# Sample columns that ride with the prompt columns in groups of 512, 264 and 264

## The diff under test

The sample columns become columns 1024 to 1039 of hT. Where the sample goes along, hT is cut into three groups of columns, 0 to 511, 512 to 775 and 776 to 1039, and each goes through the matmul, the activation and the product as one; products that fall into different targets are cut into pieces. In the gating, the sample's small products (by u, and by the weight and bias of the spatial gate) go to POOL. Without the sample, the groups are the two halves as before.

```diff
--- before.py
+++ after.py
@@ -362,8 +362,8 @@
 
     xs = alloc([128, TPS, D], F32)
     xs_s = alloc([NS, D], F32)
-    hT = alloc([128, 8, 2 * HTOK], BF16)
-    hTs = alloc([128, 8, NS], BF16)
+    hT = alloc([128, 8, 2 * HTOK + 2 * NS], BF16)
+    hTs = hT[:, :, 2 * HTOK:2 * HTOK + NS]
     gS = alloc([128, 16, NS], BF16)
     gTfS = alloc([128, NFF, NS], BF16)
     ogTS = alloc([128, 8, NS], BF16)
@@ -685,7 +685,7 @@
             self.np_, self.x, self.h, self.name = np_, x, h, name
 
     tiles = [Tile(128, xs[:, t, :], hT[:, :, t * 128:(t + 1) * 128], t) for t in range(TPS)]
-    stile = Tile(NS, xs_s[:, :], hTs[:, :, :], "s")
+    stile = Tile(NS, xs_s[:, :], hTs, "s")
     def small(kind, np_, a, b, shape=None):
 
         return part(Res(kind), np_, a, b, shape)
@@ -747,6 +747,22 @@
             out.insert(4, (stile, Res("ps"), (0, 1)))
         tail = [(T, Res("ps", 2)) for T in tiles[-last:]]
         return out + [(T, b, (0,)) for T, b in tail] + [(T, b, (1,)) for T, b in tail]
+
+    def groups_of(withs):
+
+
+        if not withs:
+            return [(0, HTOK), (HTOK, 2 * HTOK)]
+        mid = HTOK + (HTOK + NS) // 2
+        return [(0, HTOK), (HTOK, mid), (mid, 2 * HTOK + NS)]
+
+    def pieces(lo, hi):
+
+        out = []
+        for r, (a, b) in enumerate(((0, HTOK), (HTOK, 2 * HTOK), (2 * HTOK, 2 * HTOK + NS))):
+            if max(lo, a) < min(hi, b):
+                out.append((r, max(lo, a) - a, min(hi, b) - max(lo, a), max(lo, a) - lo))
+        return out
 
     filler = [None]
 
@@ -783,8 +799,8 @@
                     t3 = part(tr_, np_, 0, 512, 256)
                     gs = slice(q * 2, q * 2 + 2)
                     m3 = mixs[:, qs].rearrange("p (g c) -> p g c", c=256)
-                    tt(m3, t3, w00[:, gs].unsqueeze(2).to_broadcast([NS, 2, 256]), ALU.mult)
-                    tt(m3, m3, b00[:, gs].unsqueeze(2).to_broadcast([NS, 2, 256]), ALU.add)
+                    tt(m3, t3, w00[:, gs].unsqueeze(2).to_broadcast([NS, 2, 256]), ALU.mult, eng=POOL)
+                    tt(m3, m3, b00[:, gs].unsqueeze(2).to_broadcast([NS, 2, 256]), ALU.add, eng=POOL)
         if full is not None and i % 2:
             act(full, full, AF.Identity, scale=c(10, np_), bias=c(11, np_))
         elif full is not None:
@@ -839,21 +855,19 @@
                     pb = Res("ps")
                     mms([(PV(pb, 128, 128, k * 128), [(vg[r][:, cc, k * 128:(k + 1) * 128], wsT[:, cc // 2, :])], True,
                           True, False) for k in range(4)])
-                    ub = Res("ps")
-                    mm(PV(ub), [(W[:, kc, ci * 128:(ci + 1) * 128], hT[:, kc, r * 512:(r + 1) * 512]) for kc in range(8)])
-                    e_ = small("eb", 128, 0, HTOK)
-                    act(e_, PV(ub), AF.Gelu)
+                    es = []
+                    for lo, hi in groups_of(withs)[r:(r + 1 if r == 0 else None)]:
+                        ub = Res("ps")
+                        mm(PV(ub, 128, hi - lo), [(W[:, kc, ci * 128:(ci + 1) * 128], hT[:, kc, lo:hi])
+                                                  for kc in range(8)])
+                        er = Res("eb")
+                        act(part(er, 128, 0, hi - lo), PV(ub, 128, hi - lo), AF.Gelu)
+                        es += [(er, p) for p in pieces(lo, hi)]
                     stt(vg[r][:, cc, :].rearrange("p (a b) -> p a b", b=128), PV(pb, shape=128), lgT[:, cc:cc + 1],
                         Bc[:, cc, :].unsqueeze(1).to_broadcast([128, 4, 128]), ALU.mult, ALU.add)
-                    tt(vg[r][:, cc, :], vg[r][:, cc, :], e_, ALU.mult)
-            if withs:
-                ub = Res("ps")
-                mms([(PV(ub, 128, NS, ci * NS), [(W[:, kc, ci * 128:(ci + 1) * 128], hTs[:, kc, :]) for kc in range(8)],
-                      True, True, False) for ci in range(4)])
-                e_ = small("eb", 128, 0, 4 * NS)
-                act(e_, PV(ub, 128, 4 * NS), AF.Gelu)
-                g = gS[:, 4 * j:4 * j + 4, :].rearrange("p a b -> p (a b)")
-                tt(g, g, e_, ALU.mult)
+                    for er, (h_, c0, n_, o_) in es:
+                        g = gS[:, cc, :] if h_ == 2 else vg[r][:, cc, c0:c0 + n_]
+                        tt(g, g, part(er, 128, o_, o_ + n_), ALU.mult, eng=POOL if h_ == 2 else DVE)
         if s == 0:
             load(Wg[0:16, :], gla_w_gate_up[0], "wg0", 32768, eng=POOL, after=powers[8:9])
             load(Wg[16:17, :], gla_b_gate[0:1, :], "wg1", 2048, eng=POOL, after=powers[8:9])
@@ -887,27 +901,19 @@
             nci = w // 128
             Wa = slab("ffn_w13", li, 0, 8, jj * 512, w)
             Wb = slab("ffn_w13", li, 0, 8, DFF + jj * 512, w)
-            for r in range(2):
+            for lo, hi in groups_of(withs):
+                n = hi - lo
                 for ci in range(nci):
-                    rhs = lambda kc: hT[:, kc, r * 512:(r + 1) * 512]
                     a = Res("ps")
                     b = Res("ps")
-                    mm(PV(a), [(Wa[:, kc, ci * 128:(ci + 1) * 128], rhs(kc)) for kc in range(8)])
-                    mm(PV(b), [(Wb[:, kc, ci * 128:(ci + 1) * 128], rhs(kc)) for kc in range(8)])
-                    e_ = small("eb", 128, 0, HTOK)
-                    act(e_, PV(a), AF.Silu)
-                    tt(gTf[r][:, 4 * jj + ci, :], e_, PV(b), ALU.mult)
+                    mm(PV(a, 128, n), [(Wa[:, kc, ci * 128:(ci + 1) * 128], hT[:, kc, lo:hi]) for kc in range(8)])
+                    mm(PV(b, 128, n), [(Wb[:, kc, ci * 128:(ci + 1) * 128], hT[:, kc, lo:hi]) for kc in range(8)])
+                    er = Res("eb")
+                    act(part(er, 128, 0, n), PV(a, 128, n), AF.Silu)
+                    for h_, c0, n_, o_ in pieces(lo, hi):
+                        g = gTfS[:, 4 * jj + ci, :] if h_ == 2 else gTf[h_][:, 4 * jj + ci, c0:c0 + n_]
+                        tt(g, part(er, 128, o_, o_ + n_), PV(b, 128, n_, o_), ALU.mult)
                     fill()
-            if withs:
-                a = Res("ps")
-                b = Res("ps")
-                for bk, W in ((a, Wa), (b, Wb)):
-                    mms([(PV(bk, 128, NS, ci * NS), [(W[:, kc, ci * 128:(ci + 1) * 128], hTs[:, kc, :])
-                                                     for kc in range(8)], True, True, False) for ci in range(nci)])
-                e_ = small("eb", 128, 0, nci * NS)
-                act(e_, PV(a, 128, nci * NS), AF.Silu)
-                tt(gTfS[:, 4 * jj:4 * jj + nci, :].rearrange("p a b -> p (a b)"), e_,
-                   PV(b, 128, nci * NS), ALU.mult)
         load_gb(li, 3)
         W = {}
         for nn in range(2):
```

## The computation

```python
def swiglu(x, w13, w2):
    a, b = jnp.split(x @ w13, 2, axis=-1)
    return (jax.nn.silu(a) * b) @ w2

def spatial_gate_mixer(x, w_in, ln_g, ln_b, w_s, b_s, w_out):
    z = jax.nn.gelu(x @ w_in, approximate=False)
    u, v = jnp.split(z, 2, axis=-1)
    v = layer_norm(v, ln_g, ln_b)
    ...
    mixed = jnp.einsum('gts,bnsgc->bntgc', ws, vp) + bias
    ...
    y = (u * mixed) @ w_out

def trunk(x, ...):
    for i in range(DEPTH):          # 0: gating mixer, 1: gated linear attention
        h = rms_norm(x, norm_g[i, 0])
        m = mixer_i(h)
        x = x + rms_norm(m, norm_g[i, 1])
        h = rms_norm(x, norm_g[i, 2])
        x = x + rms_norm(swiglu(h, ffn_w13[i], ffn_w2[i]), norm_g[i, 3])
```

## The kernel as it stood

| | before |
|---|---|
| median of 3 runs | 1705.77 us (1704.28 to 1708.86) |
| the profiled execution | 1704.62 us |
| span of its slowest core (core 1) | 1703.1 us |
| spans of the 8 cores | 1683.1 to 1703.1 us |
| TensorE busy | 1629.4 us, 96% |
| VectorE busy | 708.4 us, 42% |
| ScalarE busy | 620.8 us, 36% |
| GpSimd (POOL) busy | 236.0 us, 14% |

### Its profile

How to read it: one execution, slowest core, us unless ns; L and a number is a source line. 1 busy time by engine, 2 the same in 40 slices (tenths; PEclk the granted TensorE clock), 3 DMA queues, 4 the chain that set the end, 5 groups by cost and what they waited for, 6 DMA issues and landing times.

```text
span 1703.1 us, 28009 instructions; the slowest of 8 cores (1683.1 to 1703.1 us)
## 1 busy us (share of the span) xinstructions
PE 1629.4 (96%) x10119; PEld 829.1 (49%) x10119; DVE 708.4 (42%) x1215; ACT 620.8 (36%) x1089; POOL 236.0 (14%) x330
## 2 busy tenths in 40 slices
PE   4789999999999999999998999999999999999997
PEld 2345444444456654444443444444445665444443
DVE  3566452112446654121345645333244566511123
ACT  4342351111357673111245335322244677311111
POOL 2120120001122121101112012000112122100000
PEclk9989999999999999999999999999999999999998
DMA  7985163526090085646399364957807307654411
GB/s 160 150 125 81 26 110 52 75 44 94 1 157 6 1 134 96 98 70 118 99 169 187 96 100 68 193 106 158 161 23 102 60 2 113 111 75 72 66 50 51
DMA packets 144186, 155.78 MB, mean 91 GB/s; under 512 B 7394, under 2 KB 137044, under 8 KB 144052
## 3 DMA queue, kind: packets, MB, share of 16 engines
q0 software_dynamic: 116576, 111.47, 44.3%
q1 hardware_dynamic: 27476, 42.53, 8.4%
HBM read 246.89 MB, written 18.55 MB: 156 GB/s over the span
## 4 chain that ended last, share of the span: by engine, by line
PE 83%; DMA 10%; DVE 2%; issue 2%; POOL 1%; ACT 1%; DVEq 0%; POOLq 0%; SPq 0%; ACTq 0%
PE ps L566 81%; DMA t<-sg_w_in 5%; DMA t<-gla_w_in 3%; PE ps L585 2%; DMA yp<-t 1%; DVE t L519 1%; POOL t L542 1%; DVE t L534 1%; DMA t<-xp 1%; ACT t L508 1%; POOL t L593 0%; DVE t L527 0%; DVE t L539 0%; DVEq L1167 0%; ACT L508 0%
## 5 line engine op out<-in xcount | busy, mean ns | idle before, releaser
L566 PE MATMUL ps<-t,t 128*128 128x512 bf16 (+8 forms) x9351 | 1599.4, 334 | 54.1 <-DMA t<-sg_w_in 29.1
L566 PEld LDWEIGHTS ps<-t,t 128*128 128x128 bf16 (+3 forms) x9351 | 784.3, 99 | 832.0 <-issue 76.8
L508 ACT ACTIVATE t<-ps 128x512 bf16<-128x512 f32 (+6 forms) x611 | 358.3, 601 | 793.0 <-PE ps L566 755.7
L519 DVE TENSOR_TENSOR t<-t,ps 128x512 bf16<-128x512 bf16 x188 | 123.1, 657 | 433.0 <-PE ps L566 431.4
L534 DVE SCALAR_TENSOR_TENSOR t<-ps,t,t 128x1024 f32<-128x1024 f32 (+3 forms) x212 | 161.7, 789 | 94.5 <-POOL t L542 51.0
L542 POOL TENSOR_TENSOR t<-t,t 128x1 f32<-128x1 f32 (+2 forms) x170 | 113.6, 670 | 619.9 <-DVE t L527 619.5
L508 ACT ACTIVATE t<-t 128x1024 bf16<-128x1024 f32 (+3 forms) x153 | 119.0, 779 | 202.2 <-DVE t L534 100.9
L519 DVE TENSOR_TENSOR t<-t,t 128x1024 f32<-128x1024 f32 (+7 forms) x208 | 156.3, 770 | 27.9 <-ACT t L508 19.9
L593 POOL DMA_DIRECT2D t<-ffn_w x72 | 63.5, 884 | 643.3 <-PE ps L566 626.7
L519 DVE TENSOR_TENSOR t<-ps,t 128x1024 bf16<-128x1024 bf16 (+2 forms) x84 | 90.2, 1075 | 134.8 <-PE ps L585 101.8
L508 ACT ACTIVATE t<-t,t 128x1024 bf16<-128x1024 f32 (+2 forms) x76 | 94.5, 1245 | 61.4 <-POOL t L542 60.1
(11 more groups left out here) (28 smaller groups left out, 98.1 us busy)
## 6 DMA issues: line engine op xcount, KB each, us to landing
t<-ffn_w POOLq DMA_DIRECT2D x56, 1024.0 KB, 11.2
t<-sg_w_in POOLq DMA_DIRECT2D x16, 1024.0 KB, 24.1
t<-gla_w_in POOLq DMA_DIRECT2D x12, 1024.0 KB, 17.5
t<-xp SPq DMA_DIRECT2D x16, 512.0 KB, 11.6
t<-sg_w_out POOLq DMA_DIRECT2D x8, 1024.0 KB, 14.3
t<-st_in SPq DMA_DIRECT2D x64, 128.0 KB, 3.8
yp<-t SPq DMA_DIRECT2D x16, 512.0 KB, 2.8
sts<-t SPq DMA_DIRECT2D x64, 128.0 KB, 4.6
```

What stands on the lines that cost most here:

```text
L508: return e.activation(out=rz(out), in_=rz(in_), func=func, scale=scale, **kw)
L519: return P.op(eng, lambda e: e.tensor_tensor(out=rz(out), in0=rz(a), in1=rz(b), op=op), [a, b], [out], cost, prio=prio)
L566: ins_ = e.matmul(o, rz(l), rz(r), start=a, stop=b)
```

## On the chip

Faster: a run takes 0.75% less time than it did.

The changed kernel takes 1693.7 us (median of 6 runs, 1688.67 to 1708.55) beside 1707.32 us of the kernel before (median of 6): ratio 0.9925, 95% interval 0.9908 to 0.9943. That is faster by 0.6 to 0.9%, or by 12.8 us (9.7 to 15.7).

The account below looks back on a forecast made before the run. TensorE was taken to set the pace where the change acts, without gaps: 21 us of matmuls removed, 9 us added, net 12 to 13 us less. Forecast 1693 us, range 1684 to 1702; faster 0.83, within 0.3% 0.11, slower 0.06.

Parts of the forecast that it names:

- The price of what went: Channel mixers and gating's u: 832 matmuls of 16 sample columns removed, 25 ns each, 21 us in all.
- The price of what came: Same places: 512 columns become 264 and 264, adding 832 matmuls at about 10 ns each, 9 us.
- The strongest way to the other side: Matmuls of 264 columns: each pair costs 26 ns more than what it replaces, about 1727 us; slower given 0.06.

## Review

### Why the prediction was right

The forecast was 1693 us, from 12 to 13 us less TensorE time on a path without gaps; 1693.7 us were measured, by the ratio 12.8 us (9.7 to 15.7) below the kernel before.

*What bounds the kernel.* The forecast said that in the FFN TensorE sets the pace and nothing absorbs a saving. It held: the two stages that hold the sample's FFNs became 6.0 us shorter (the shortest core of each kernel) and 6.7 us shorter (every core), and TensorE had no idle time ahead of any of the 1664 matmuls of 264 columns.

*The main cause* is the merge of columns: 832 matmuls that moved only 16 columns are gone, and the 16 columns ride along in matmuls of 264. With the sample columns taken out of the merge and everything else of the change kept, the kernel took 1706.36 us, 0.9999 (0.9979 to 1.0019) of the kernel before. With the merge in the two FFNs alone it took 1692.51 us, 0.9926 (0.99 to 0.9952), no less of a gain than the whole change within the intervals.

*The price of what went.* The forecast read 25 ns for a 16-column matmul from the spacing of evictions, although its record lasts 169 ns. The spacing is the right reading: 832 x 25.3 ns is 21 us. What the 25 ns go into is another question. It is not the number of weight columns: in the kernel before, eight matmuls of 16 columns whose weights have 16 columns instead of 128 follow each other by 26 ns as well, seven steps in 0.18 us. That is a single stretch (instructions by shape, TensorE, core 1, 480.84 to 481.03 us, in which all eight start):

```profile
L566 PE MATMUL ps<-t,t 128*16 128x16 bf16 x8 | 0.4, 170 | 0.0
```

The Trainium skill ("TensorE: Matmul & The Clock Gate", section "Wait — 56ns, not 53.3ns?") says that start to start never drops below about 25 ns, however few columns move; both figures of the trace agree.

*The price of what came.* The forecast took 0.414 ns a column from two latencies and a fixed 3.6 ns a matmul from a spacing of 216 ns at 512 columns, about 10 ns for each pair. Measured, 264 columns take 112.9 ns, so a pair costs 225.9 ns where 512 columns cost 215.6: 10.3 ns. The saving is 215.6 + 25.3 - 225.9 = 15.0 ns, times 832 is 12.5 us. A kernel with 704 matmuls more and no more columns confirmed how small the fixed part is: 2.7 ns each in the FFN's dense stretch. The same page of the Trainium skill, in its section "Back-to-back issue gap", gives columns over 2.4 GHz plus 2.5 ns for a single warm matmul, by which 264 columns would take an estimated 112.5 ns; the trace has 112.9. The same section of the Trainium skill says that a stream of 512-column matmuls with weight loads runs at about 131 ns each; here the trace contradicts it, with 215.6 ns at a granted clock of 1.00.

*The strongest way to the other side* priced 256 columns at 130 ns, by busy time over count, hence 264 at 133 ns, and came to 1727 us. It was false: 264 columns took 112.9 ns. Busy time divided by count is a price only where an engine runs that shape alone; over the whole span the 256-column matmuls stand in small groups, and each group's latency is counted in.

*The gating.* The forecast counted the 128 sample matmuls of the gating with the rest, 1.9 us, and expected no harm from the sample factor being wanted earlier. With the change in the gating alone the kernel took 1706.12 us, 0.9988 (0.997 to 1.0005): no harm, and a gain too small to be shown. That VectorE was crowded there was true (busy for all of the 27 us from 115 to 142 us in the kernel before) and made no difference, since TensorE did not wait for it there: with the small products back on VectorE the kernel took 1692.14 us, 0.9919 (0.9896 to 0.9941), and TensorE waited as little in that stage as with POOL.

*What stays open.* By whole blocks the saving is a little above the 15.0 ns: 29.24 us before and 28.21 us after for a block with 64 such pairs (means of four blocks), 16 ns a pair, 11.3 us for the 704 pairs of the FFNs. Of the 12.7 us by which the two stages shrank, 0.8 us were gone already in the kernel that keeps all of the change but the merge (its last stage takes 377.8 to 377.9 us on seven of eight cores, beside 378.7), so a little comes from layout, POOL or order. What is left, 0.6 us, has no cause that was shown, and the interval of the time is far wider than it.

### What to carry to other kernels

A few columns moved by themselves are dear: here 16 columns cost 25 ns for each set of weights, where the same 16 cost an estimated 7 ns inside wider ones (0.414 ns a column, from the latencies of 256 and 512 columns). Let them ride with a neighbour, and if the neighbour is full, cut it in two (264 and 264 here; other cuts were not tried), because a further matmul of some 250 columns cost only some 3 ns where TensorE was fed. Price a pipelined matmul by the spacing of the evictions behind it in a stretch of one shape, never by its record's duration or by busy time over count of a whole span. Relief for an engine that TensorE did not wait for was worth nothing, and smaller pieces opened gaps at the seams between stages that cost more than the pieces themselves.

### What the runs showed of the hardware that was not expected

In the kernel with the FFN's columns in four groups (256, 256, 264, 264), TensorE's granted clock stood at 0.50, the lower of its two levels (1.2 of 2.4 GHz), from 243 to 249 us, after two waits of TensorE of 1.7 and 1.8 us and during a third of 1.5 us, with short matmuls between them. So 5.0 us of waits in 10 us cost about 7.7 us. In the changed kernel, with 0.8 us of idle time at the same place, the clock stayed at 1.00.

POOL needs longer than VectorE for the sample's products of 16 partitions and 512 columns. Instructions by shape, POOL in the changed kernel, then VectorE in the kernel with the products back on it (mean ns in the middle):

```profile
L519 POOL TENSOR_TENSOR t<-t,t 16x512 bf16<-16x512 bf16 x4 | 4.7, 1180 | 0.6 <-POOL t L519 0.2
...
L519 POOL TENSOR_TENSOR t<-t,t 16x512 bf16<-16x512 f32 x4 | 4.2, 1061 | 16.1 <-DVE t L519 16.1
```

```profile
L519 DVE TENSOR_TENSOR t<-t,t 16x512 bf16<-16x512 f32 x4 | 2.7, 672 | 0.0
L519 DVE TENSOR_TENSOR t<-t,t 16x512 bf16<-16x512 bf16 x4 | 2.7, 670 | 0.0
```

That is POOL at 1.8 times (bf16 factors) and 1.6 times (f32) VectorE's time, and the kernel was no slower for it: 1693.7 us with these products on POOL and 1692.14 us with them on VectorE.
